# Three low halves of the up-projection weights made on GpSimd beside a layer norm

**Profile.** The page is one execution under the profiler, slowest core; times in us unless marked ns, Lnnn a source line. Parts: engine busy times, 40 slices in busy tenths (PEclk is TensorE's granted clock), DMA queues, the critical chain, the costliest instruction groups (busy, mean ns, idle before and its releaser), DMA issues.

```text
span 2103.5 us, 34148 instructions
## 1 busy us (share of the span) xinstructions
PE 2071.7 (98%) x10910; PEld 1767.3 (84%) x10910; DVE 1464.3 (70%) x2315; ACT 882.1 (42%) x1148; POOL 21.3 (1%) x32
## 2 busy tenths in 40 slices
PE   8999999999999999999999999999999999999997
PEld 7877888888888888888888877888888888888886
DVE  5467677677677776454599988776776777774545
ACT  4455454444444443343200016454444444443432
POOL 1000000000000000000000000000000000000001
PEclk9999999999999999999999999999999999999999
DMA  7533546656656666565744425566666566576553
GB/s 245 192 123 127 175 154 183 200 183 186 196 177 200 189 220 206 184 201 194 225 145 140 135 81 181 159 187 203 188 182 198 180 192 197 174 242 236 195 192 130
DMA packets 313263, 383.67 MB, mean 182 GB/s; under 512 B 23119, under 2 KB 236159, under 8 KB 312145
## 3 DMA queue, kind: packets, MB, share of 16 engines
q1 hardware_dynamic: 311552, 373.38, 56.5%
q0 software_dynamic: 1360, 7.34, 1.0%
q10 hardware_dynamic: 288, 2.10, 0.2%
HBM read 380.24 MB, written 2.10 MB: 182 GB/s over the span
## 4 chain that ended last, share of the span: by engine, by line
PE 95%; DVE 2%; ACT 1%; DMA 0%; POOL 0%; issue 0%; SPq 0%; POOLq 0%; DVEq 0%; ACTq 0%
PE ps L349 31%; PE ps L345 15%; PE ps L247 11%; PE ps L249 11%; PE ps L248 11%; PE ps L1616 10%; PE ps L262 1%; PE ps L264 1%; PE ps L263 1%; PE ps L1506 1%; DMA x<-in_x_dram 0%; PE ps L1532 0%; PE ps L682 0%; PE ps L1627 0%; PE ps L1516 0%
## 5 line engine op out<-in xcount | busy, mean ns | idle before, releaser
L215 DVE TENSOR_TENSOR w_lo<-raw,w_hi 128x1024 fp32r<-128x1024 f32 x640 | 781.5, 1225 | 492.4 <-ACT w_hi L210 484.2
L349 PE MATMUL ps<-xT,w_hi 128*128 128x512 f32 x2800 | 960.7, 394 | 0.0
L210 ACT ACTIVATE w_hi<-raw 128x1024 fp32r<-128x1024 f32 x640 | 675.4, 1058 | 629.4 <-PE ps L249 319.2
L345 PE MATMUL ps<-xT,w_lo 128*128 128x256 f32 x2800 | 750.1, 278 | 0.0
L349 PEld LDWEIGHTS ps<-xT,w_hi 128*128 128x128 f32 x2800 | 513.9, 188 | 107.1
L345 PEld LDWEIGHTS ps<-xT,w_lo 128*128 128x128 f32 x2800 | 526.1, 188 | 14.8
L247 PE MATMUL ps<-w_hi,hT 128*128 128x512 f32 x832 | 326.5, 392 | 2.8 <-DVE hT L1400 2.7
L248 PE MATMUL ps<-w_lo,hT 128*128 128x512 f32 x832 | 324.7, 390 | 0.0
L249 PE MATMUL ps<-w_hi,hT 128*128 128x512 f32 x832 | 324.6, 390 | 0.0
L247 PEld LDWEIGHTS ps<-w_hi,hT 128*128 128x128 f32 x832 | 156.6, 188 | 37.5 <-issue 5.1
L249 PEld LDWEIGHTS ps<-w_hi,hT 128*128 128x128 f32 x832 | 156.5, 188 | 32.7
(11 more groups left out here) (166 smaller groups left out, 1314.0 us busy)
## 6 DMA issues: line engine op xcount, KB each, us to landing
raw<-in_ffn_w_up_dram SPq DMA_DIRECT2D x704, 256.0 KB, 3.2
raw<-in_ffn_w_down_dram SPq DMA_DIRECT2D x352, 256.0 KB, 3.0
raw<-in_attn_wq_dram SPq DMA_DIRECT2D x64, 256.0 KB, 3.0
raw<-in_attn_wo_dram SPq DMA_DIRECT2D x64, 256.0 KB, 3.0
in_even<-in_conv_w_in_dram SPq DMA_DIRECT2D x64, 256.0 KB, 3.4
in_odd<-in_conv_w_in_dram SPq DMA_DIRECT2D x64, 256.0 KB, 3.9
raw<-in_conv_w_out_dram SPq DMA_DIRECT2D x64, 256.0 KB, 3.2
raw<-in_attn_wk_dram SPq DMA_DIRECT2D x16, 256.0 KB, 5.9
```

Source lines behind the costliest of these rows:

```text
L210: nc.scalar.activation(w_hi[:, slot, :], raw[:, slot, :], ACT.Copy).then_inc(hi_ready, 1)
L215: v.tensor_tensor(w_lo[:, slot, :], raw[:, slot, :], w_hi[:, slot, :].bitcast(F32), ALU.subtract).then_inc(lo_ready, 1)
L345: nc.tensor.matmul(ps[:, bank, 0:T], wl, xT[:, k, 0:T], start=False, stop=False, skip_group_check=True)
L349: mm = nc.tensor.matmul(ps[:, bank, :], wh, xT[:, k, :], start=(k == 0), stop=(k == KD - 1), skip_group_check=True)
```

**Old kernel.**

| | us |
|---|---|
| median of 3 runs | 2106.11 |
| the profiled execution, its own time | 2105.24 |
| its span, first to last instruction | 2103.5 |
| TensorE busy in the span | 2071.7 |
| VectorE busy | 1464.3 |
| ScalarE busy | 882.1 |
| GpSimd busy | 21.3 |
| low halves on VectorE (line 215), 640 of them | 781.5 |

**Computes.**

```
for i in range(DEPTH):                                  # DEPTH = 2
    y = attention(x, ...) if i == 0 else conformer_conv_module(x, ...)
    x = layer_norm(ALPHA * x + y, norm_g[i, 0], norm_b[i, 0])
    u = causal_depthwise_conv(x @ ffn_w_up[i], ffn_dw[i])   # 2048 -> 11264, 3 taps
    gate, val = split(u, 2)
    x = layer_norm(ALPHA * x + (silu(gate) * val) @ ffn_w_down[i], norm_g[i, 1], norm_b[i, 1])
```

**Patch.** GpSimd gets six more instructions in its program, in two groups of three: in front of the DMA for the next norm's rows, it waits until all low halves of the turns before are made, and then, as each high half of slots 0, 1 and 2 appears, makes the low half. VectorE leaves these three out, and waits for `lo_ready` in front of the low half of slot 3. The number of low halves, their inputs and the loads stay the same.

```diff
@@ gpsimd
             pool.dma_start(v_shift[0:CHUNK, 1], v_tok[CHUNK:P, 0]).then_inc(v_shifted, 16)
+            def first_los(name):
+                pool.wait_ge(lo_ready, TURN[name] * RING)
+                for slot in range(RING - 1):
+                    pool.wait_ge(hi_ready, TURN[name] * RING + slot + 1)
+                    nc.gpsimd.tensor_tensor(w_lo[:, slot, :], raw[:, slot, :], w_hi[:, slot, :].bitcast(F32),
+                                            ALU.subtract).then_inc(lo_ready, 1)
+            first_los("up0")
             load_rows(pool, 0, "down0")
+            first_los("up1")
             load_rows(pool, 2, "down1")
@@ norm_dve, n = 0 and 2
                         low(v, n, 0, slice(0, 1))
                         low(v, n, 0, slice(1, 2))
-                        take_lo(v, turn, 0)
                         centre(v, n, 1, 2)
                         low(v, n, 1)
-                        take_lo(v, turn, 1)
                         affine(v, n, 3)
                         centre(v, n, 1, 3)
                         low(v, n, 2)
-                        take_lo(v, turn, 2)
                         low(v, n, 3)
                         affine(v, n, 5)
+                        v.wait_ge(lo_ready, turn * RING + RING - 1)
                         take_lo(v, turn, 3)
```

**Forecast.** TensorE, busy for 98% of the span, was taken as the bound. Per place 2.87 us late less 0.70 gives 2.17; 2105.24 + 4.3 = 2109.5, and the median 0.9 higher gives 2110.4 us, range 2104.5 to 2115.0.

**After the run.** Change in run time: +0.15%.

The changed kernel takes 2109.81 us, the median of 22 runs (2108.06 to 2111.76); the kernel before, timed beside it, 2106.51 us (22 runs, 2105.35 to 2108.75). The ratio is 1.0015 [1.0009, 1.0021]: 3.3 us or 0.15% slower, more than its interval leaves to chance and less than the 0.2% bound of the prediction. The forecast was 2110.4.

A forecast was written before the change was run, and what follows sets the result against it.

The forecast's parts named there:

- the 0.2% bound of the prediction: Whole kernel: a difference of 0.2%, 4.2 us, is about what a measurement tells from no change.
- step 1: Block 0's second centring pass, held by GpSimd's first pass (277.08 to 279.48), ends at 280.02, 2.48 us late.
- the clock: Rival: TensorE's clock falls in the longer pause around turning x, 1.6 us a place, 2113.6 us; chance 0.17.
- granted clock under 1.00: Sign of a wrong prediction: TensorE's granted clock below 1.00 between the norm and the first group.
- The lateness: At each up-projection start, block 1's centring and TensorE's first product come 2.87 us late.
- Step 3: Block 1's rstd product, due at 284.27, stands until 284.82; block 1's centring starts 2.87 us late.
- GpSimd's pass: One 128x1024 subtraction on GpSimd beside the norm takes 2.4 us, bounds 1.26 and 2.52.
- The wait removed: TensorE's wait for the first low half at line 320 disappears, giving back 0.70 us a place, 1.4 in all.
- GpSimd doesn't hold the norm: Rival: GpSimd doesn't hold up the norm, only the gain of 2 x 0.70 stays, 2104.7 us; chance 0.12.
- holds only the product: Rival: only block 1's two-input rstd product is held, centring goes free, 2.2 us in all, 2108.3; chance 0.15.
- GpSimd's three passes shut VectorE out: Rival: three GpSimd passes follow without letting VectorE in, centring 7.28 us late, 13.2 in all, 2119.3; chance 0.08.
- The costs put at nothing: VectorE's new wait before slot 3's low half, earlier loads, GpSimd's queue, and TensorE's lead (line 349) cost nothing.

The follow-up runs named there:

- run 1: Changed kernel with only slot 0's low half on GpSimd, started after block 0's centring; VectorE makes slots 1 and 2: 2103.87 us, ratio 0.9988.
- run 4: Changed kernel with ten identity products ahead of the wait for centred x and 37 instead of 28 behind block 0's turning: 2108.72 us, ratio 1.0009.
- run 2: Changed kernel with only slot 0's low half on GpSimd, started without waiting for the centring: 2108.16 us, ratio 1.0008.
- run 7: Kernel before, plus two GpSimd zero-writing passes of 3072 columns behind block 0's centring, VectorE keeping all low halves: 2110.18 us in one execution.
- run 5: Kernel before, plus three GpSimd zero-writing passes (1024, 3072, 3072 columns) beside the norm, VectorE keeping all low halves: 2114.75 us, ratio 1.0039.
- run 6: Changed kernel with each of GpSimd's three low halves made in two passes of 512 columns: 2113.10 us, ratio 1.0030.
- run 3: Changed kernel with all three GpSimd low halves started only after block 0's centring: 2113.47 us, ratio 1.0031.

**Why the prediction came out as it did.**

The order of events was right at each step. Two terms of the sum were mis-sized, the larger of them the length of the hold on the second centring pass (step 1), and the clock, which the sum left out as a rival, fell at both places of the profiled execution. That granted clock under 1.00 is one of the signs that the prediction named as showing it wrong.

- *The lateness*, given as 2.87 a place, measured 10.50 - 8.29 = 2.21. Step 1 had the pass end 2.48 late; it ended 280.18 - 277.12 = 3.06 behind the start of the first where it had been 1.00, so 2.06 late. GpSimd is recorded not from the end of the first centring pass but from 0.18 us into it (277.30), and its pass, 2.60 us by the record, ended 2.78 behind that start instead of 2.94; and the centring ended 0.28 us behind it, not a whole 0.54. Step 3 was near: the product stood until GpSimd was through, 0.32 us longer. The wait for ScalarE's `std` ahead of it was shorter by about 0.15 (0.27 us, against 0.42 in run 1, whose centring isn't held). 2.06 + 0.32 - 0.15 = 2.23.
- *GpSimd's pass*, taken as 2.4 us: 2.36 for the third, 2.39 alone in run 1, about midway between VectorE's factor (2.24) and twice the 128x512 pass (2.52). The first two are recorded with 2.60 and 2.56; each has a centring pass of VectorE at its start, so they may include a wait of GpSimd's own.
- *The wait removed*, taken from the earlier trace rows as 0.70, gave back 0.95 (run 1). The row counts only the idle time up to 286.69. Without the wait the products with `w_lo` start 1.00 us behind those with `w_hi` (run 1: 284.74 to 285.74), since they overlap their ends; with it, 286.69 - 284.83 = 1.86. That is 0.86, and the group with `w_lo` itself takes another 0.1 (0.74 against 0.64).
- *The sum without the clock* is thus 2.21 - 0.95 = 1.26 a place, which run 4 measured, and 2.5 in all instead of 4.3. That is the part mis-sized: 1.8 us.
- *The clock* was a rival with 1.6 us a place and a chance of 0.17. It fell at both places of the profiled execution, for 1.43 and 1.52: the price was near. 2 x 1.26 + 1.43 + 1.52 = 5.5, with the 0.58 ahead 6.1 of the measured 6.2. In the timed runs it is not always so: the four with a mean granted clock of 0.994 took 2111.1 to 2111.8 us, the six with 0.997 took 2108.1 to 2109.3. The gap of about 2.8 is the size of two such falls, and the median lies between. That the clock at these two places is what parts the timed runs is argued from this, not shown: only one of them has a profile, and the kernel before parts by its mean clock too, though its profile has no fall there (beside runs 1 to 4, sixteen executions with 0.996 took 2105.5 to 2106.9 us, twelve with 0.995 2106.9 to 2110.9).
- So that the forecast's 4.3 is near the measured 3.3 is in part luck: the lateness too long by 0.66 and the gain too small by 0.25 a place made it 1.8 us too high, and what the sum left out, most likely the clock in part of the runs, put some 0.8 us back.
- *The rivals.* That GpSimd doesn't hold the norm, or holds only the product, fell with the 2.60 us centring and with run 2. That GpSimd's three passes shut VectorE out fell too: between the first and the second of them the waiting centring pass went through (279.90 to 280.18), though GpSimd's passes don't wait for each other.
- *The costs put at nothing* held: no wait of TensorE at lines 345 and 349, and the DMAs that now load beside the pause (share 0.79 from 285 to 288) kept no instruction waiting there.
- *One reading* was too small: the high halves lie ready 8.6 to 11.7 us before VectorE takes them up, not 6 to 9 (slot 0 from 276.57 to 285.42, slots 1 and 2 from 279.00 to 287.61 and 290.70). Nothing in the sum hangs on it.

What stays open: the medians of runs 2 and 4 lie 1.4 and 2.0 us above before, where their profiles give 1.95 and 2.5, and run 1 lies 2.9 below where its profile gives 1.9. One source of differences of that size shows in the traces: in runs 4 and 7 the stretch between the two places, from line 345 at the first to the centring at the second, took 1063.9 and 1064.0 us, against 1062.3 before and at most 1062.8 in the others. At the start of w_out, a place that no edit touches and where the clock falls in the kernel before too, the first products ran at the lower level for 5.7 us in run 4 (from 1265.82) and for 3.1 us before (from 1263.99). How often that happens in the timed runs, and how much of the medians it explains, stays open.

**What to carry to other kernels.**

Work moved to an idle GpSimd isn't free for VectorE: place it, by a wait if need be, beside passes with one SBUF input, and clear of passes like the centring (fast, one input) and, if GpSimd reads, of passes with two; here the same pass cost 1.0 us a place or gave 0.95 by where it began. Move only as much as is waited for: one low half of three was. And when such a hold lengthens a pause of TensorE, look at the granted clock behind the pause before adding up.

**What the runs showed of the hardware.**

- A centring pass that waits for GpSimd ends 0.27 to 0.28 us after GpSimd's pass does (2.60, 1.52 and 1.38 us held; 280.18 against 279.90, 279.42 against 279.15, 278.02 against 277.74), though alone it is recorded with 0.54. So about half of its recorded time seems to go by without what GpSimd holds; in keeping with that is GpSimd's pass starting inside the first centring pass. The recorded starts don't tell which comes first: in run 5 the first centring pass is recorded 0.15 us ahead of GpSimd's (276.64, 276.79) and still ended behind it, in the changed kernel it is 0.18 us ahead (277.12, 277.30) and took its usual 0.55.
- In run 4, with 19 more products with the identity, the granted clock was 1.00 in the stretch where it had been 0.54, though TensorE started the real products no earlier. In run 5 the clock came back while nothing but turnings and products with the identity ran: 0.50 from 281 to 284, 0.88 in the next microsecond, 1.00 from 285 on.
- Of TensorE's waits, the one behind the 28 products with the identity sorts the runs. Where it was 0.49 us (before), 0.50 (run 1) or 0.78 (run 2), or where run 4 filled it, the clock stayed at 1.00 through the first products; where it was 1.09 (changed kernel), 1.29 (run 7), 2.71 (run 6) or 2.93 (run 3), it fell, to between 0.50 and 0.70 in a stretch of 3 us. Runs with the same wait ahead of the first turning differ: 1.42 us in run 2 and 1.41 in the changed kernel. Run 5 stands outside this order: its clock was low during the 28 already, with no wait behind them; it was 1.00 through the first products at both places and then 0.51 from 291 to 294, at the first place alone. All this is one profile of each run, whose two places agree but for run 5.
- GpSimd's times for the shapes met: 128x1024 subtraction 2.36 to 2.39 us where nothing held it, 128x512 subtraction 1.26 to 1.53, filling of 128x1024 0.95 and of 128x3072 2.66 to 2.82.
